# Accumulators emptied by token halves beside attentions, another order of first loads, and a reordered recurrent-gate stage

## The diff under test

The change has three parts.

- Evictions by token halves. In the last chunk of a block TensorE does all of row half 0, then all of row half 1 (`mm_rows`), and tells of each; ScalarE or VectorE copies each half out as it is told, and the next block's first chunk waits for each half by itself. This is done where `acc(0)` is used again at once: the blocks beside the attentions, the first merge blocks and the first output blocks of layers AB and CD.
- The first loads. The identity matrix gets a semaphore of its own; TensorE transposes it into an unused bank 10 times before the first activations and 14 times behind them; ScalarE does one small copy while it waits; the small tables of GpSimd's queue wait for the third load of `x`; the loads of `x` stand behind the weight chunks 1, 3 and 5, and the first weight split stands ahead of the first activation split. The transposes of `x` come a chunk later, and the sums of squares behind them.
- Layer CD. The second round of gate matmuls is one chunk earlier, the weight splits stand ahead of the exponentials and the steps round them, the gelu of the first `y` block comes behind the transposes of keys and queries, and the product `ii * xc` moves from GpSimd to VectorE.

```diff
+        def mm_rows(pe, q, k, lhs, kts, out, first, last, w=BW, free=None):
+            if free is not None:
+                pe.wait_ge(row0_free, free[0])
+            m = mm_half(pe, q, k, lhs, kts, out, 0, first, last, w)
+            if last:
+                m.then_inc(row0_pe, 1)
+            if free is not None:
+                pe.wait_ge(acc_free, free[1])
+            mm_half(pe, q, k, lhs, kts, out, 1, first, last, w).then_inc(chunk_used, 1)
...
-            sp.dma_start(ident[:], d["ident"]).then_inc(head_in, 16)
+            sp.dma_start(ident[:], d["ident"]).then_inc(ident_in, 16)
             load_x(0)
             sp.dma_start(pk[:], d["pack"]).then_inc(head_in, 16)
...
-                if k < 3:
-                    load_x(k + 1)
+                if k in (1, 3, 5):
+                    load_x((k + 1) // 2)
...
+            pool.wait_ge(x_in[2], 16)
             pool.dma_start(rel_sb, d["rel_bias"]).then_inc(small_in, 16)
...
-            pool.wait_ge(lru_a, 4)
-            nc.gpsimd.tensor_tensor(ii, ii, xc, ALU.mult).then_inc(lru_p, 1)
...
-            pe.wait_ge(head_in, 32)
+            pe.wait_ge(ident_in, 16)
+            def warm(n):
+                for j in range(n):
+                    nc.tensor.transpose(ps[:, 7, P * (j % 4):P * (j % 4 + 1)], ident[:], ident[:])
+            def turn_first(j):
+                if j == 0:
+                    warm(10)
+                turn_x(j)
+                if j == 0:
+                    warm(14)
-            mm_block(pe, 0, 0, 0, lh, need=(lhs_ready, 0), turns=turn_x, turn_at=0)
+            mm_block(pe, 0, 0, 0, lh, need=(lhs_ready, 0), turns=turn_first)
...
-                    if c % 8 == 0:
-                        pe.wait_ge(acc_free, U_B + c // 8 if c else U_B - 1)
-                    mm_chunk(pe, Q_B, c, lh, (2 * (c % 8), 2 * (c % 8) + 1), acc(0), c % 8 == 0, c % 8 == 7)
+                    kts = (2 * (c % 8), 2 * (c % 8) + 1)
+                    if c == 0:
+                        pe.wait_ge(acc_free, U_B - 1)
+                    if c > 0 and c % 8 == 0:
+                        mm_rows(pe, Q_B, c, lh, kts, acc(0), True, False, free=(c // 8, U_B + c // 8))
+                    elif c % 8 == 7:
+                        mm_rows(pe, Q_B, c, lh, kts, acc(0), False, True)
+                    else:
+                        mm_chunk(pe, Q_B, c, lh, kts, acc(0), c == 0, False)
... (the merge blocks and out_chunks of AB and CD in the same way)
@@ y0_each, y1_each @@
+                if c == 6:
+                    lru_round(1)
...
-                if c == 1:
-                    turn(pe, T_CD + 5, kr2, (rope_v, 2), n=1)
-                if c == 4:
-                    turn(pe, T_CD + 6, qrow.rearrange("p t h c -> p t (h c)"), (rope_v, 3))
+                if c == 5:
+                    turn(pe, T_CD + 5, qrow.rearrange("p t h c -> p t (h c)"), (rope_v, 3))
+                if c == 7:
+                    turn(pe, T_CD + 6, zy[:, :, 0:BW], (acc_free, U_CD + 5))
...
-            def scaled(b, u, used, dst, scale, par, w=BW, func=ACT.Copy):
-                act.wait_ge(chunk_used, used)
+            def scaled(b, u, used, dst, scale, par, w=BW, func=ACT.Copy, row0=None):
+                act.wait_ge(*((chunk_used, used) if row0 is None else (row0_pe, row0)))
                 for tt in range(2):
+                    if tt == 1 and row0 is not None:
+                        act.wait_ge(chunk_used, used)
                     i = nc.scalar.activation(dst(tt), acc(par, w)[:, tt, :], func, scale=scale[:, tt:tt + 1])
+                    if tt == 0 and row0 is not None:
+                        i.then_inc(row0_free, 1)
                 i.then_inc(acc_free, 1)
-            act.wait_ge(head_in, 32)
+            act.wait_ge(ident_in, 16)
+            nc.scalar.activation(st[:, 82:83], ident[:, 0:1], ACT.Copy)
+            act.wait_ge(head_in, 16)
             for j in range(4):
+                if j == 0:
+                    split_hi(act, 0, (0,))
                 turn_hi(act, j, tiles(lh, 4 * j), gains("norm_mix")[:, 4 * j:4 * j + 4])
...
@@ ScalarE in layer CD @@
             lru_gates(0)
-            splits(40, 42)
+            splits(40, 43)
             lru_gates(1)
-            splits(42, 43)
+            splits(43, 44)
             evict(4, 40, lambda tt: zy[:, tt, 0:BW])
-            splits(43, 44)
             lru_gates(2)
             splits(44, 45)
             lru_gates(3)
-            splits(45, 47)
+            splits(45, 48)
+            act.wait_ge(tp_done, T_CD + 5)
+            nc.scalar.activation(krT, tp4[:, 0, :], ACT.Copy).then_inc(thi_done, 1)
             evict(5, 44, lambda tt: zq[:, tt, 0:BW], "rq")
             lru_exp()
-            turned(T_CD + 4, gy[0], ACT.Gelu_apprx_tanh)
-            splits(47, 48)
+            splits(48, 49)
             evict(6, 46, lambda tt: zq[:, tt, BW:2 * BW], "rq")
+            splits(49, 50)
             lru_tanh()
...
-                        dve.wait_ge(chunk_used, 8 * q + o + done)
-                        nc.vector.tensor_copy(parts[done // 4 - 1], acc(0)).then_inc(acc_free, 1)
+                        n, to = done // 4 - 1, parts[done // 4 - 1]
+                        if n < 2:
+                            dve.wait_ge(row0_pe, r + n + 1)
+                            nc.vector.tensor_copy(to[:, 0, :], acc(0)[:, 0, :]).then_inc(row0_free, 1)
+                            dve.wait_ge(chunk_used, 8 * q + o + done)
+                            nc.vector.tensor_copy(to[:, 1, :], acc(0)[:, 1, :]).then_inc(acc_free, 1)
...
@@ VectorE in layer CD @@
-            splits(44, 47)
+            splits(40, 48)
+            dve.wait_ge(lru_a, 4)
+            chain(nc.vector.tensor_tensor(ii, ii, xc, ALU.mult))
             dve.wait_ge(lru_a, 5)
             chain(nc.vector.tensor_tensor(mul, decay_a, decay_a, ALU.mult))
```

More of the change, by code:

```diff
@@ L188, in build_program @@
         conv_a, conv_m, hid_hi, hid_ready = [sem(n) for n in ("conv_a", "conv_m", "hid_hi", "hid_ready")]
-        aux_in, lru_v, lru_a, lru_p, rope_v, rope_a = [sem(n) for n in ("aux_in", "lru_v", "lru_a", "lru_p", "rope_v", "rope_a")]
+        aux_in, lru_v, lru_a, rope_v, rope_a = [sem(n) for n in ("aux_in", "lru_v", "lru_a", "rope_v", "rope_a")]
+        row0_pe, row0_free = [sem(n) for n in ("row0_pe", "row0_free")]
         ST = {n: st[:, 2 * i:2 * i + 2] for i, n in enumerate(
@@ L330, in mm_half @@
             return m
+        def mm_rows(pe, q, k, lhs, kts, out, first, last, w=BW, free=None):
[7 more added lines that the diff above has]
+            mm_half(pe, q, k, lhs, kts, out, 1, first, last, w).then_inc(chunk_used, 1)
         def mm_block(pe, q, u, par, lhs, k0=0, nch=NCH, kt0=0, w=BW, hook=None, need=None, turns=None,
-                     hook_at=1, each=None, turn_at=1):
+                     hook_at=1, each=None, turn_at=1, rows=False):
             if turns is not None:
@@ L351, in mm_block @@
                     pe.wait_ge(need[0], need[1] + c // 2 + 1)
-                mm_chunk(pe, q, k0 + c, lhs, (kt0 + 2 * c, kt0 + 2 * c + 1), acc(par, w), c == 0, c == nch - 1, w)
+                kts = (kt0 + 2 * c, kt0 + 2 * c + 1)
+                if rows and c == nch - 1:
+                    mm_rows(pe, q, k0 + c, lhs, kts, acc(par, w), False, True, w)
+                else:
+                    mm_chunk(pe, q, k0 + c, lhs, kts, acc(par, w), c == 0, c == nch - 1, w)
                 if c == hook_at and hook is not None:
@@ L721, in build_program @@
         AMID_OUT = (0, 1, OUT_PARTS)
+        R_M, R_AB, R_CD = 6, 11, 14
         def amid(plan, i):
@@ L1013, in merge_chunks @@
                     n, k = c // 12, c % 12
+                    j = k if k < 8 else k - 8
+                    rows, kts = lh if k < 8 else mh, (2 * j, 2 * j + 1)
                     if k in (0, 8):
-                        pe.wait_ge(acc_free, U_M + 2 * n + k // 8)
-                    j = k if k < 8 else k - 8
-                    mm_chunk(pe, Q_M, c, lh if k < 8 else mh, (2 * j, 2 * j + 1), acc(0), k in (0, 8), k in (7, 11))
+                        e = 2 * n + k // 8
+                        mm_rows(pe, Q_M, c, rows, kts, acc(0), True, False, free=(R_M + e, U_M + e))
+                    elif n < 2 and k in (7, 11):
+                        mm_rows(pe, Q_M, c, rows, kts, acc(0), False, True)
+                    else:
+                        mm_chunk(pe, Q_M, c, rows, kts, acc(0), False, k == 7)
             merge_chunks(0, AMID_C[0])
@@ L1137, in _, with out_chunks @@
                 mm_block(pe, Q_AB + b, U_AB + b, b % 2, lh, w=w, k0=0 if b < AB_POOL else O2,
-                         need=(lhs_ready, T_X1) if b == 0 else None, each=each)
+                         need=(lhs_ready, T_X1) if b == 0 else None, each=each, rows=b == len(AB_BLOCKS) - 1)
             pe.wait_ge(ix_r, IDX_HEADS)
-            pe.wait_ge(acc_free, U_AB + 11)
-            def out_chunks(q, o, u, c0, c1):
+            pe.wait_ge(acc_free, U_AB + 10)
+            def out_chunks(q, o, u, r, c0, c1):
```

(121 more changed lines are left out.)

14 lines of the change are left out of this document (6 added, 8 removed).

## The computation

```python
# first block
h = rms_norm(x, norm_mix)
(a_q, ..., merge_gate) = jnp.split(h @ w_in, SPLIT_POINTS, axis=-1)
branches = jnp.stack([o_a, o_b, o_c], axis=2)          # three attentions
y = jnp.einsum('bsmc,mcd->bsmd', branches, w_branch)
gate = jax.nn.sigmoid(merge_gate.reshape(b, s, N_BRANCHES, D_MODEL))
x = x + jnp.sum(gate * y, axis=2) @ w_out
x = x + jnp.square(jax.nn.relu(rms_norm(x, norm_mlp) @ w_mlp_in)) @ w_mlp_out
# second block, layer CD
c_q, c_kv, k_rope, x_lru, y_gate = jnp.split(h @ w_in, cuts, axis=-1)
q = rms_norm_2(c_q, q_norm_g) @ w_q_up
kv = rms_norm_2(c_kv, kv_norm_g) @ w_kv_up
xc = causal_dwconv(x_lru, conv_w, conv_b)
gate_r = jax.nn.sigmoid(xc @ wa + ba)                  # block-diagonal
gate_i = jax.nn.sigmoid(xc @ wx + bx)
a = jnp.exp(-8.0 * gate_r * jax.nn.softplus(-lam))
bterm = jnp.sqrt(-jnp.expm1(2.0 * log_a)) * (gate_i * xc)
_, h = lax.associative_scan(combine, (a, bterm), axis=1)
d_out = h * jax.nn.gelu(y_gate, approximate=True)
m = jnp.concatenate([c_out, d_out], axis=-1) @ w_out   # every layer also has a channel mixer
```

## The kernel as it stood

| what | value |
|---|---|
| median of three runs | 3317.89 us (3316.63 to 3318.22) |
| the profiled execution's own time | 3317.34 us |
| its span in the profile | 3315.5 us |
| TensorE matmul busy | 3270.1 us (99%) |
| VectorE busy | 1903.4 us (57%) |
| ScalarE busy | 1618.1 us (49%) |
| GpSimd busy | 187.1 us (6%) |
| TensorE busy in 0 to 20 us | 9.82 us of 20.00 |
| TensorE busy in 2560 to 2640 us (part of CD) | 37.08 + 36.12 us of 80.00 |

### Profiler output for the unedited kernel

One profiled execution on the slowest core, in us unless ns is written; L12 is line 12 of the kernel. 1 busy time (PEld: TensorE's weight loads), 2 busy tenths in 40 slices (PEclk: granted clock), 3 DMA queues, 4 the chain that ended last, 5 costly groups with the idle time before them and its releaser, 6 DMA issues.

```text
span 3315.5 us, 40461 instructions
## 1 busy us (share of the span) xinstructions
PE 3270.1 (99%) x15346; PEld 2721.1 (82%) x15346; DVE 1903.4 (57%) x2393; ACT 1618.1 (49%) x2308; POOL 187.1 (6%) x195
## 2 busy tenths in 40 slices
PE   8999999999999999999999999999999999999999
PEld 7888888888888888888978888888888778888887
DVE  5566555455554545555565675655665657664655
ACT  6555544444443434344444465545555746553553
POOL 0022200010000000001000200000010010000000
PEclk9999999999999999999999999999999999999999
DMA  7845666666666666665656566666656446666664
GB/s 241 243 133 153 166 178 192 195 184 199 185 189 191 188 191 184 194 186 174 197 157 188 161 191 188 186 191 188 184 178 194 154 136 193 185 185 195 184 184 159
DMA packets 323920, 608.79 MB, mean 184 GB/s; under 512 B 19468, under 2 KB 46424, under 8 KB 323120
## 3 DMA queue, kind: packets, MB, share of 16 engines
q1 hardware_dynamic: 320256, 594.05, 59.9%
q0 software_dynamic: 3504, 12.52, 1.4%
HBM read 603.22 MB, written 3.28 MB: 183 GB/s over the span
## 4 chain that ended last, share of the span: by engine, by line
PE 95%; DVE 2%; ACT 1%; DMA 1%; issue 0%; POOL 0%; SPq 0%; DVEq 0%; ACTq 0%
PE ps L309 29%; PE ps L311 29%; PE ps L310 29%; PE ps L366 2%; PE ps L469 1%; DVE w_lo L295 1%; PE ps L493 1%; PE ps L327 1%; PE ps L329 1%; PE ps L328 1%; PE ps L458 0%; DMA raw<-w_in 0%; ACT w_hi L284 0%; ACT late L1334 0%; PE ps L495 0%
## 5 line engine op out<-in xcount | busy, mean ns | idle before, releaser
L295 DVE TENSOR_TENSOR w_lo<-raw,w_hi 128x1024 fp32r<-128x1024 f32 (+3 forms) x1138 | 1370.4, 1242 | 752.2 <-ACT w_hi L284 736.0
L284 ACT ACTIVATE w_hi<-raw 128x1024 fp32r<-128x1024 f32 (+3 forms) x1138 | 1143.0, 1044 | 654.0 <-DMA raw<-w_mlp_out 130.5
L309 PE MATMUL ps<-w_hi,l_hi 128*128 128x512 f32 (+3 forms) x2800 | 1089.1, 389 | 11.5 <-DVE w_lo L295 6.5
L311 PE MATMUL ps<-w_hi,l_lo 128*128 128x512 f32 (+3 forms) x2800 | 1077.3, 385 | 0.0
L310 PE MATMUL ps<-w_lo,l_hi 128*128 128x512 f32 (+3 forms) x2800 | 1076.1, 384 | 0.0
L309 PEld LDWEIGHTS ps<-w_hi,l_hi 128*128 128x128 f32 x2800 | 526.5, 188 | 115.8 <-DVE w_lo L295 4.1
L311 PEld LDWEIGHTS ps<-w_hi,l_lo 128*128 128x128 f32 x2800 | 526.0, 188 | 104.0
L310 PEld LDWEIGHTS ps<-w_lo,l_hi 128*128 128x128 f32 x2800 | 526.8, 188 | 98.5 <-issue 0.3
L309 PE MATMUL ps<-w_hi,m_hi 128*128 128x512 f32 (+1 forms) x1536 | 597.2, 389 | 8.8 <-DVE main L2134 5.5
L311 PE MATMUL ps<-w_hi,m_lo 128*128 128x512 f32 (+1 forms) x1536 | 593.1, 386 | 0.0
L310 PE MATMUL ps<-w_lo,m_hi 128*128 128x512 f32 (+1 forms) x1536 | 592.7, 386 | 0.0
(11 more groups left out here) (332 smaller groups left out, 1764.6 us busy)
## 6 DMA issues: line engine op xcount, KB each, us to landing
raw<-ffn_up SPq DMA_DIRECT2D x256, 512.0 KB, 3.8
raw<-w_in SPq DMA_DIRECT2D x176, 512.0 KB, 3.7
raw<-w_mlp_in SPq DMA_DIRECT2D x128, 512.0 KB, 3.8
raw<-w_mlp_out SPq DMA_DIRECT2D x128, 512.0 KB, 3.9
raw<-ffn_down SPq DMA_DIRECT2D x128, 512.0 KB, 4.0
raw<-ab_w_in SPq DMA_DIRECT2D x64, 512.0 KB, 3.6
raw<-w_branch SPq DMA_DIRECT2D x48, 512.0 KB, 3.9
raw<-cd_w_in SPq DMA_DIRECT2D x40, 512.0 KB, 3.8
```

What stands on the lines that cost most here:

```text
L284: nc.scalar.activation(w_hi[:, k % RING, 0:n], raw[:, k % RING, 0:n], ACT.Copy).then_inc(hi_done, 1)
L295: nc.vector.tensor_tensor(w_lo[:, k % RING, 0:n], raw[:, k % RING, 0:n], w_hi[:, k % RING, 0:n].bitcast(F32), ALU.subtract).then_inc(lo_do ...
L309: nc.tensor.matmul(o, xh, hi[:, j, :], start=first and j == 0, stop=False)
L311: m = nc.tensor.matmul(o, xl, hi[:, j, :], start=False, stop=last and j == len(kts) - 1)
```

## A guess before measuring

TensorE, busy 99% of the span, was taken as the bound, so only idle gaps could give gains: 4.3 + 9 + 4.2 = 17.5 us, less 1.5 us, so 3318 - 16 = 3302 us, with 3295 to 3311 us holding it 8 times in 10.

## Measured

The kernel needs nearly the same time, 0.45% less.

The changed kernel took 3302.59 us (median of six runs, 3299.02 to 3306.15) against 3317.89 us before (six runs as well). That is 15.3 us less, a ratio of 0.9955 with a 95% interval of [0.9942, 0.9968].

A forecast was written before the change was run, and what follows sets the result against it.

The forecast's parts named there:

- 1.5 us given back: Whole kernel: allowance of 1.5 us, taken off the 17.5 us gain, for waits that come back elsewhere.
- The term for the halves: Where one accumulator is used again: half-copies hide under the other half's matmuls, taking 9 us of 10.5 us of waits.
- The term for the start: First loads and first matmuls: earlier table load, earlier loads and splits, and fewer slow matmuls gain 4.3 us.
- the table load: Start of the kernel: loading the ScalarE table early takes it off the chain, 1.3 us gained.
- earlier loads and splits: Start of the kernel: transposes not waiting for packed gains and first chunk split first, about 2 us gained.
- slow matmuls: Start of the kernel: first matmuls at 0.43 us against 0.23 later; work letting the clock rise gains about 1 us.
- The term for layer CD: Layer CD: product moved to VectorE and splits put ahead of exponentials and a table load gain 4.2 us.
- The product that GpSimd shared with VectorE's splits: Layer CD: GpSimd's 4.62 us product overlaps two VectorE splits taking 5.95 us together; moving it is within the 4.2 us.
- The way to the other side: Layer CD: VectorE late for several chunks, idle time lowering the clock, ending at 3326 us; slower by over 0.2%: chance 0.02.

## Looking back

### Why the prediction was right, and where its terms were not

**The main cause of the gain is the eviction by token halves.** Alone it takes the kernel from 3317.95 to 3309.50 us, 8.45 us of the 15.3 us. The prediction of 3302 us was met within 1 us, from 9 us for the halves, 4.3 us for the start, 4.2 us for layer CD, and 1.5 us given back. That closeness is partly luck. Alone the three parts took off 8.45, 2.0 and 3.6 us, 14.1 us against the 17.5 us taken, and the 1.5 us set aside covered part of the excess; the 1.2 us between 14.1 and the 15.3 us of the whole is less than single runs scatter. The term for the halves was near its size, and for the reason given, that half of a copy hides under the matmuls of the other half: TensorE waited in nine places, 10.5 us in all, for a whole accumulator, and by halves 4.3 us of that remain. In the trace after, the last half of a block and its copies beside a first-block attention look like this (the timeline of ScalarE):

```profile
283.39 0.69 ACT L1395 ACTIVATE main<-ps,stats 128x512 f32<-128x512 f32 x1 [1.20 <-PE ps L330]
284.75 0.69 ACT L1395 ACTIVATE main<-ps,stats 128x512 f32<-128x512 f32 x1 [0.67 <-PE ps L330]
```

The copies start 1.36 us apart, which is six matmuls of 0.23 us, and TensorE doesn't wait where it waited 1.35 us before. Two more waits for the last eviction ahead of a mixer's output, shown as "issue" before (1.40 us in AB, 1.17 us in CD), were not in the sum; in the trace of the whole change they are gone too (with the halves alone 0.60 us of the second stays). So 8.8 us of waits are gone, near the 9 us taken, though not all of them are the ones that were counted.

**Where the halves leave a wait, VectorE is late.** Five waits of 0.8 to 0.9 us remain, all behind VectorE. The first in layer AB, from VectorE's and TensorE's timeline after:

```profile
1824.82 0.56 DVE L573 SCALAR_TENSOR_TENSOR late<-ps,main 128x384 f32<-128x384 f32 x1 [1.12 <-PE ps L485]
1825.41 0.42 DVE L576 TENSOR_REDUCE stats<-late 128x1 f32<-128x256 f32 x1
1825.75 0.28 DVE L577 TENSOR_REDUCE stats<-late 128x1 f32<-128x128 f32 x1
1825.94 0.68 DVE L2197 COPY main<-ps 128x512 f32<-128x512 f32 x1
...
1826.68 0.50 PE L328 MATMUL ps<-w_hi,m_hi 128*128 128x512 f32 x1 [0.91 <-DVE main L2197]
```

The block's last matmul had started at 1823.30 us, but the copy stands behind attention work in VectorE's order. The gain here is only that TensorE waits for 0.68 us of copy instead of 1.2 us.

**The term for the start was mis-sized: 4.3 us were taken, and the part gave 2.5 us in the trace of the whole change, and alone 1.9 us at the first matmuls of its trace and 2.0 us in the median.** The prediction took 1.3 us for the table load, 2 us for earlier loads and splits, and 1 us for slow matmuls, and added them. The table load did leave the chain. The Trainium skill, in "ScalarE: Activation LUTs", section "What ACT_TABLE_LOAD costs", puts such a load at about 1283 ns; the 1.28 us here agree. But what it had hidden behind it came forward: the first weight chunk lands at 7.92 us, and its high part, its low part and the first activation split end at 11.19 us, after 1.07 + 1.22 + 0.80 us.

How much is the clock's, the changed kernel without its 24 transposes of the identity shows. There the 13th weight matmul has a lead of 0.8 us on the kernel before, and with them 2.6 us. So by these traces table, loads and splits together were worth 0.8 us and not 3.3, and the clock 1.8 us, nearly twice what was taken for it. TensorE has been at work from 2.54 us on, and its matmuls run at 0.23 us from the second one; without those transposes it had done only eight others before, and they run at 0.43 us, the lower of the two levels of 1.2 and 2.4 GHz (they take 0.43 us as well from 2619 to 2622 us of the trace after, at a granted clock of 0.50). Two things blur the split. The first chunk lands at 7.25 us in the trace without these transposes, at 7.92 us after the change and at 8.58 us in that of the start's part alone, so each share is known to about 0.7 us. And the two act on each other: a first matmul that comes sooner finds TensorE's clock still low, and twelve run at 0.43 us there, against four in the kernel before. In the medians the transposes did not stand clear of the scatter (3303.85 us without them, 3302.59 us with them).

**The term for layer CD came out near its size, 4.2 us taken and 3.6 us measured alone, but it is a difference of two larger ones.** Five waits, 1.71, 0.28, 0.93, 0.44 and 3.44 us, are gone, 6.8 us in all, in the trace with this part alone as well; the prediction counted only part of them. They went with the part as a whole, and only the product's share was taken apart (1.60 us, below). The 1.71 us stood between two gate rounds in a row, and moving one of them a chunk ahead puts weight matmuls between. A new wait of 2.91 us came in return. The prediction had set 1.5 us aside for waits that come back, and looked for them with VectorE; this one is ScalarE's (its timeline after):

```profile
2613.53 1.03 ACT L1720 ACTIVATE late<-ps 128x1024 f32<-128x1024 f32 x1 [3.08 <-PE ps L382]
2614.45 1.05 ACT L285 ACTIVATE w_hi<-raw 128x1024 fp32r<-128x1024 f32 x1
2615.94 1.06 ACT L1777 ACTIVATE m_hi<-main 128x1024 fp32r<-128x1024 f32 x1 [0.45 <-DVE main L2380]
2616.91 1.04 ACT L285 ACTIVATE w_hi<-raw 128x1024 fp32r<-128x1024 f32 x1
2617.86 1.24 ACT L1395 ACTIVATE main<-ps,stats 128x512 f32<-128x512 f32 x2
...
2619.15 0.80 PE L310 MATMUL ps<-w_hi,m_hi 128*128 128x512 f32 x1 [2.91 <-ACT main L1395]
```

The gelu, moved behind the last chunk of the y block, stands ahead of that block's eviction, and so do two splits and a copy. It appears with CD's part alone (2.92 us) and in no kernel that keeps the old order. With the eviction put ahead of the gelu, a wait of 1.97 us for the next eviction took its place. So it was ScalarE's work ahead of an eviction that came back.

**The product that GpSimd shared with VectorE's splits was rightly named as a cost.** Put back on GpSimd in the changed kernel, it runs for 4.63 us and three splits take 7.08 us instead of 3.50, with a new wait of 1.60 us on TensorE. The Trainium skill, in "GPSIMD Engine Reference", section "Specifications", says that GpSimd's SBUF interfaces are shared with VectorE and contend with VectorE instructions that have two SBUF inputs. A weight split is such an instruction, and the trace agrees. In the median this cost did not show (3301.69 us against 3302.59).

**The way to the other side did not happen.** It had VectorE late for several chunks of layer CD, with idle time that lowers the clock, and 3326 us. VectorE took the 2.29 us product, and in the trace after TensorE has no wait over 0.25 us for a weight split in that stage.

### What to carry to other kernels

Where one accumulator is used again at once and the next matmuls work on it by halves as well, empty it by halves: the last chunk's second half hides one copy and the next chunk's first half the other, as long as the engine that copies isn't held by earlier work in its own order. Don't add the pieces of a start-up chain: take one away in thought, find what then comes last (here the landing of the first weight chunk and its splits), and count only the distance to that. When work of an engine is moved behind a block's last chunk, look for the eviction that it will now stand in front of.

### What the runs showed of the hardware that was not expected

The granted clock of TensorE falls in places that one trace doesn't foretell. With the product back on GpSimd, and in the same way with the eviction ahead of the gelu, it is halved for a time between 120 and 130 us, with TensorE busy all the time. What it did just before is the same in the traces in which the clock falls there and after the change, where it doesn't: 2.5 us of small matmuls, two of 384 columns and sixteen of 32 (122.02 to 124.58 us with the product on GpSimd, 122.11 to 124.67 us after the change). That they are the cause is not shown. In these two kernels the new wait in layer CD is followed by no half clock. After the change itself it is the other way round: nothing at 120 us, and a half-clock stretch behind the wait of 2.91 us, as the kernel before has one behind its wait of 3.44 us. The windows view (window and its length, then busy time of TensorE, its weight loads, VectorE, ScalarE and GpSimd, granted clock, DMA share, GB/s), with the product back on GpSimd:

```profile
120.00:130.00 10.00, 10.00 (x59) 8.73 (x58) 4.24 (x8) 3.94 (x6) 0.85 (x1) 0.83 0.55 133
2620.00:2630.00 10.00, 7.83 (x38) 6.57 (x39) 7.23 (x7) 9.42 (x14) 0.00 (x0) 1.00 0.36 107
```

and after the change:

```profile
120.00:130.00 10.00, 10.00 (x72) 8.65 (x71) 4.18 (x8) 4.27 (x7) 0.85 (x1) 1.00 0.55 154
...
2620.00:2630.00 10.00, 10.00 (x46) 8.20 (x46) 5.35 (x5) 8.05 (x13) 0.00 (x0) 0.89 0.31 96
```

Some of the scatter between runs goes with the clock. The six runs of the changed kernel have mean granted clocks of 0.999 for 3299.02 and 3301.37 us, 0.998 for 3302.48 to 3304.73 us, and 0.997 for 3306.15 us; the kernel before goes from 1.000 at 3315.84 us to 0.996 at 3326.37 us. Two places in code that the change doesn't touch add to it: the waits for splits at 140 to 155 us, from 1.7 to 4.1 us in all over the traces, and a spot in the MLP near 1210 us, where TensorE idles 0.54 us before, not at all after, and 0.68 and 1.43 us without the transposes of the identity. The profiled run after the change is 3.6 us faster than its median, so its trace is 18.2 us shorter where the medians differ by 15.3 us; which of these made it so, no trace of a slower run of it shows. Effects of 1 to 2 us could be read here from single waits only.
